# Layer norm behind the expert stages: one token tile normed inside the stage, the other at its end

### What does this kernel compute?

```python
def first_block(x, mem, ...):
    for i in range(DEPTH):                       # DEPTH = 2
        ...                                      # mixer and cross attention
        x = layer_norm(DN_ALPHA * x + mix, ln1_g[i], ln1_b[i])
        y = peer_ffn(x, peer_w_q[i], peer_subkeys[i], peer_u[i], peer_v[i])
        x = layer_norm(DN_ALPHA * x + y, ln2_g[i], ln2_b[i])
    return x

def peer_ffn(x, w_q, subkeys, u_tab, v_tab):     # 8 heads, 16 rows of each table per head and token
        ...                                      # queries, scores, two levels of top 16
        gw = jax.nn.softmax(fv, axis=-1)
        u = u_tab[eid]
        act = jax.nn.gelu(jnp.einsum('nhkd,nd->nhk', u, xb), approximate=False)
        coef = gw * act
        return jnp.einsum('nhk,nhkd->nd', coef, v_tab[eid])
```

### Which lines change?

The norm behind the expert stages becomes a function per tile in four parts: the sum of ALPHA x and the stage's output; statistics and variance; centring and gain; scale and bias. For tile 0 VectorE runs part 0 in step 10 ahead of row product 4, part 1 in step 10 behind the selection for step 11, part 2 in step 11 and part 3 in step 12, each ahead of row product 4. ScalarE takes tile 0's square root behind the coefficients of step 10. For tile 1 all four parts follow step 15. The norm behind the mixers keeps its order. The scratch in `stat` is the same, split by tile.

```diff
@@ -431,41 +431,80 @@
         x_hi, x_lo = over("x_hi", "x_fm", 0, KD, S), over("x_lo", "mix_fm", 0, KD, S)
 
 
-        def dve_layer_norm(i, which, g, b):
-
-            dve.wait_ge(pe_steps, count_of(f"acc {which}{i}"))
+        ln_bn, ln_ag, ln_std = (stat[:, 0:24].rearrange("p (t a b) -> p t a b", t=2, a=2),
+                                stat[:, 24:28].rearrange("p (t b) -> p t b", t=2), stat[:, 28:30])
+
+        def dve_ln_sum(t):
+
+            dve.scalar_tensor_tensor(x_tok[:, t, :], x_tok[:, t, :], ALPHA, acc_rows(t), ALU.mult, ALU.add).then_inc(dve_steps, VE.step())
+
+        def dve_ln_stats(t):
+
+            for h in range(2):
+                dve.bn_stats(ln_bn[:, t, h, :], x_tok[:, t, 512 * h:512 * h + 512]).then_inc(dve_steps, VE.step())
+
+        def dve_ln_centred(t, g):
+
+            dve.scalar_tensor_tensor(x_tok[:, t, :], x_tok[:, t, :], ln_ag[:, t, 0:1], row(g, VE), ALU.subtract, ALU.mult).then_inc(
+                dve_steps, VE.step(f"row {g}"))
+
+        def dve_ln_scaled(t, b, label):
+
+            dve.scalar_tensor_tensor(x_tok[:, t, :], x_tok[:, t, :], ln_std[:, t:t + 1], row(b, VE), ALU.mult, ALU.add).then_inc(
+                dve_steps, VE.step(label))
+
+        def dve_layer_norm(i, g, b):
+
+            dve.wait_ge(pe_steps, count_of(f"acc mix{i}"))
             for t in range(TT):
-                dve.scalar_tensor_tensor(x_tok[:, t, :], x_tok[:, t, :], ALPHA,
-                                                 acc[:, 2 * t:2 * t + 2, :].rearrange("p a b -> p (a b)"), ALU.mult, ALU.add).then_inc(dve_steps, VE.step())
-            dve.wait_ge(dve_steps, VE.n)
-            found[f"acc {which}{i} read"] = (VE.who, VE.n)
-            bn, ag, rstd = stat[:, 0:24].rearrange("p (t a b) -> p t a b", t=2, a=2), stat[:, 24:28].rearrange("p (t b) -> p t b", t=2), stat[:, 28:30]
+                dve_ln_sum(t)
+            dve.wait_ge(dve_steps, VE.n)
+            found[f"acc mix{i} read"] = (VE.who, VE.n)
             for t in range(TT):
-                for h in range(2):
-                    dve.bn_stats(bn[:, t, h, :], x_tok[:, t, 512 * h:512 * h + 512]).then_inc(dve_steps, VE.step())
+                dve_ln_stats(t)
             dve.wait_ge(dve_steps, VE.n)
             for t in range(TT):
-                dve.bn_aggr(ag[:, t, :], bn[:, t, :, :].rearrange("p a b -> p (a b)")).then_inc(dve_steps, VE.step())
-            dve.wait_ge(dve_steps, VE.n)
-            dve.tensor_scalar(rstd, ag[:, :, 1], LN_EPS, None, ALU.add).then_inc(dve_steps, VE.step(f"var {which}{i}"))
-
-            gr, br = row(g, VE), row(b, VE)
+                dve.bn_aggr(ln_ag[:, t, :], ln_bn[:, t, :, :].rearrange("p a b -> p (a b)")).then_inc(dve_steps, VE.step())
+            dve.wait_ge(dve_steps, VE.n)
+            dve.tensor_scalar(ln_std, ln_ag[:, :, 1], LN_EPS, None, ALU.add).then_inc(dve_steps, VE.step(f"var mix{i}"))
             for t in range(TT):
-                dve.scalar_tensor_tensor(x_tok[:, t, :], x_tok[:, t, :], ag[:, t, 0:1], gr, ALU.subtract, ALU.mult).then_inc(
-                    dve_steps, VE.step(f"row {g}"))
-            dve.wait_ge(dve_steps, VE.n)
-            dve.wait_ge(act_steps, count_of(f"std {which}{i}"))
-            dve.reciprocal(rstd, rstd).then_inc(dve_steps, VE.step())
+                dve_ln_centred(t, g)
+            dve.wait_ge(dve_steps, VE.n)
+            dve.wait_ge(act_steps, count_of(f"std mix{i}"))
+            dve.reciprocal(ln_std, ln_std).then_inc(dve_steps, VE.step())
             dve.wait_ge(dve_steps, VE.n)
             for t in range(TT):
-                dve.scalar_tensor_tensor(x_tok[:, t, :], x_tok[:, t, :], rstd[:, t:t + 1], br, ALU.mult, ALU.add).then_inc(
-                    dve_steps, VE.step(f"x {which}{i}.{t}"))
+                dve_ln_scaled(t, b, f"x mix{i}.{t}")
             dve.wait_ge(dve_steps, VE.n)
             found[f"row {b}"] = (VE.who, VE.n)
-            found[f"x {which}{i}"] = (VE.who, VE.n)
-            if which == "peer" and i == DEPTH - 1:
-                for t in range(TT):
-                    found[f"x ffn00.{t}"] = found[f"x {which}{i}.{t}"]
+            found[f"x mix{i}"] = (VE.who, VE.n)
+
+        def dve_peer_ln(i, t, part):
+
+            g, b = f"ln2g{i}", f"ln2b{i}"
+            if part == 0:
+                dve.wait_ge(pe_steps, count_of(f"v used {PR_K * (NJ * i + PR_HEADS * (t + 1)) - 1}"))
+                dve_ln_sum(t)
+                dve.wait_ge(dve_steps, VE.n)
+                found[f"acc peer{i} read"] = (VE.who, VE.n)
+            elif part == 1:
+                dve_ln_stats(t)
+                dve.wait_ge(dve_steps, VE.n)
+                dve.bn_aggr(ln_ag[:, t, :], ln_bn[:, t, :, :].rearrange("p a b -> p (a b)")).then_inc(dve_steps, VE.step())
+                dve.wait_ge(dve_steps, VE.n)
+                dve.tensor_scalar(ln_std[:, t:t + 1], ln_ag[:, t, 1:2], LN_EPS, None, ALU.add).then_inc(dve_steps, VE.step(f"var peer{i}.{t}"))
+            elif part == 2:
+                dve_ln_centred(t, g)
+            else:
+                dve.wait_ge(act_steps, count_of(f"std peer{i}.{t}"))
+                dve.reciprocal(ln_std[:, t:t + 1], ln_std[:, t:t + 1]).then_inc(dve_steps, VE.step())
+                dve.wait_ge(dve_steps, VE.n)
+                dve_ln_scaled(t, b, f"x peer{i}.{t}")
+                dve.wait_ge(dve_steps, VE.n)
+                found[f"row {b}"] = (VE.who, VE.n)
+                found[f"x peer{i}"] = (VE.who, VE.n)
+                if i == DEPTH - 1:
+                    found[f"x ffn00.{t}"] = (VE.who, VE.n)
 
         def act_sqrt(name, v):
             act.sqrt(spare, spare).then_inc(act_steps, AC.step())
@@ -823,7 +862,7 @@
             dve.wait_ge(act_steps, count_of("read m.11"))
             for t in range(TT):
                 dve.tensor_tensor(h_tok[:, t, :], h_tok[:, t, :], o_sig[:, t, :], ALU.mult).then_inc(dve_steps, VE.step("y mlstm"))
-            dve_layer_norm(0, "mix", "ln1g0", "ln1b0")
+            dve_layer_norm(0, "ln1g0", "ln1b0")
 
         a_flat = area(7948, 16)
 
@@ -911,6 +950,8 @@
                     act.wait_ge(dve_steps, count_of(f"dots {i}.{j - 1}"))
                     act.activation(gel[b], dots[b], ACT.Gelu).then_inc(act_steps, AC.step(f"gelu {i}.{j - 1}"))
                     act.wait_ge(dve_steps, count_of(f"coef {i}.{j - 1}"))
+                    if j == PR_HEADS + 3:
+                        act_sqrt(f"peer{i}.0", ln_std[:, 0:1])
                     for k in range(PR_K):
                         g = PR_K * (NJ * i + j - 1) + k
                         if j > 1:
@@ -1012,12 +1053,17 @@
                 dve_dots(i, j, 0, 4)
                 if j:
                     dve_coef(i, j - 1)
+                if PR_HEADS + 2 <= j < PR_HEADS + 5:
+                    dve_peer_ln(i, 0, (0, 2, 3)[j - PR_HEADS - 2])
                 dve_dots(i, j, 4, 8)
                 if j + 1 < NJ:
                     dve_select(i, j + 1)
+                if j == PR_HEADS + 2:
+                    dve_peer_ln(i, 0, 1)
                 dve_dots(i, j, 8, PR_K)
             dve_coef(i, NJ - 1)
-            dve_layer_norm(i, "peer", f"ln2g{i}", f"ln2b{i}")
+            for part in range(4):
+                dve_peer_ln(i, 1, part)
 
         u_table, v_table = (A[n].rearrange("l e d -> (l e) d") for n in ("peer_u", "peer_v"))
 
@@ -1145,7 +1191,7 @@
             for c in range(4):
                 dve.wait_ge(act_steps, count_of(f"read r.gate{c}"))
             dve.tensor_tensor(mix_fm[R, 0:RG_B, :], r_g[R, :, :], gg[R, :, :], ALU.mult).then_inc(dve_steps, VE.step("y rglru"))
-            dve_layer_norm(1, "mix", "ln1g1", "ln1b1")
+            dve_layer_norm(1, "ln1g1", "ln1b1")
 
 
         hn = area(0, TT, D)
@@ -2006,7 +2052,7 @@
                 act_sqrt(f"mix{i}", stat[:, 28:30])
                 x_transposed(f"xp{i}t", AC, x_fm)
                 act_peer(i)
-                act_sqrt(f"peer{i}", stat[:, 28:30])
+                act_sqrt(f"peer{i}.1", ln_std[:, 1:2])
             act_ffn(0, 0)
             act_s5()
             act_ffn(0, 2, ffn_chunks(1, 0)[:EARLY])
```

### What does the profiler show before the change?

How to read it: one execution, slowest core, us unless ns; L and a number is a source line. 1 busy time by engine, 2 the same in 40 slices (tenths; PEclk the granted TensorE clock), 3 DMA queues, 4 the chain that set the end, 5 groups by cost and what they waited for, 6 DMA issues and landing times.

```text
span 3054.2 us, 29765 instructions
## 1 busy us (share of the span) xinstructions
PE 2530.4 (83%) x10910; PEld 1737.0 (57%) x10910; DVE 1679.8 (55%) x3410; ACT 799.8 (26%) x1499; POOL 1062.8 (35%) x1155
## 2 busy tenths in 40 slices
PE   8978777778778986877777778988889989997898
PEld 7847322223324664332222338976759979875797
DVE  0135666676753337766667635647525545464454
ACT  1111221212211412222121124334324343324332
POOL 0002777777772016777777740015300000000000
PEclk9979888998899998888888988998799989998899
DMA  6415999999995349999999973551036545521353
GB/s 226 152 62 204 404 409 409 407 405 403 409 404 195 115 154 399 409 407 408 400 409 403 409 301 124 200 162 53 16 116 193 193 135 190 202 88 42 125 188 116
DMA packets 322209, 766.87 MB, mean 251 GB/s; under 512 B 22064, under 2 KB 172496, under 8 KB 322064
## 3 DMA queue, kind: packets, MB, share of 16 engines
q0 software_dynamic: 150208, 546.77, 45.5%
q1 hardware_dynamic: 170576, 217.69, 21.9%
q10 hardware_dynamic: 1280, 0.50, 0.1%
HBM read 763.83 MB, written 1.05 MB: 250 GB/s over the span
## 4 chain that ended last, share of the span: by engine, by line
PE 53%; DVE 15%; DMA 14%; POOL 10%; issue 6%; ACT 2%; ACTq 0%; DVEq 0%; POOLq 0%
PE ps L267 29%; PE acc L267 23%; DMA arena<-in_peer_u,arena 13%; POOL arena L1029 9%; DVE arena L994 2%; DMA arena<-in_peer_v,arena 1%; DVE arena L925 1%; DVE arena L931 1%; DVE arena L927 1%; DVE arena L929 1%; DVE arena L923 1%; PE ps L325 1%; DVE arena L957 1%; DVE arena L961 0%; DVE arena L963 0%
## 5 line engine op out<-in xcount | busy, mean ns | idle before, releaser
L267 PE MATMUL acc<-arena 128*128 128x512 f32 (+2 forms) x2362 | 1044.9, 598 | 331.6 <-ACT arena L918 278.9
L267 PEld LDWEIGHTS acc<-arena 128*128 128x128 f32 x2362 | 464.1, 206 | 908.4 <-issue 579.7
L1029 POOL DMA_INDIRECT arena<-in_peer_u,arena x512 | 487.2, 952 | 420.2 <-DVE arena L967 242.1
L1029 POOL DMA_INDIRECT arena<-in_peer_v,arena x512 | 482.0, 941 | 207.1 <-issue 126.6
L299 DVE TENSOR_TENSOR lo_ring<-ring,hi_ring 128x2048 fp32r<-128x2048 f32 x132 | 302.0, 2289 | 329.7 <-ACT hi_ring L291 329.4
L994 DVE CUSTOM_DVE_ANT_0 arena<-arena,ps 128x1024 f32<-128x1024 f32 x256 | 306.7, 1219 | 214.3 <-DMA arena<-in_peer_u,arena 213.7
L994 DVE CUSTOM_DVE_ANT_0 arena<-arena,acc 128x1024 f32<-128x1024 f32 x256 | 305.6, 1219 | 191.6 <-DMA arena<-in_peer_u,arena 190.7
L267 PE MATMUL ps<-x_hi,hi_ring 128*128 128x256 f32 x1408 | 401.5, 285 | 11.1 <-DVE x_lo L1210 11.1
L267 PE MATMUL ps<-x_hi,lo_ring 128*128 128x256 f32 x1408 | 400.2, 284 | 0.0
L267 PE MATMUL ps<-x_lo,hi_ring 128*128 128x256 f32 x1408 | 398.0, 283 | 0.0
L291 ACT CAST hi_ring<-ring 128x2048 fp32r<-128x2048 f32 x132 | 250.6, 1900 | 435.8 <-PE ps L267 333.7
(11 more groups left out here) (341 smaller groups left out, 2249.1 us busy)
## 6 DMA issues: line engine op xcount, KB each, us to landing
ring<-in_ffn_w SPq DMA_DIRECT2D x132, 1024.0 KB, 5.4
ring<-in_peer_w_q SPq DMA_DIRECT2D x16, 1024.0 KB, 5.4
ring<-in_mlstm_w_in SPq DMA_DIRECT2D x12, 1024.0 KB, 5.2
arena<-in_peer_u,arena POOLq DMA_INDIRECT x512, 8.9
arena<-in_peer_v,arena POOLq DMA_INDIRECT x512, 8.6
ring<-in_cv_w_in SPq DMA_DIRECT2D x8, 1024.0 KB, 5.5
ring<-in_rglru_w_in SPq DMA_DIRECT2D x8, 768.0 KB, 4.8
ring<-in_w_out SPq DMA_DIRECT2D x5, 1024.0 KB, 4.9
```

The source lines that it names most:

```text
L267: return pe.matmul(o, l, r, start=first, stop=last)
L1029: pool.indirect_dma_start(ring_[:, g % slots, :], None, table, bass.IndirectOffsetOnAxis(ix[j % 4][:, k:k + 1].bitcast(U32), 0), element_o ...
```

### How long did it take before?

| | us |
|---|---|
| median of 3 runs | 3051.56 (3043.96 to 3056.59) |
| the profiled execution, its own time | 3055.92 |
| its span in the trace | 3054.2 |
| TensorE busy | 2530.4 (83%) |
| VectorE busy | 1679.8 (55%) |
| ScalarE busy | 799.8 (26%) |
| GpSimd busy | 1062.8 (35%) |
| norm after stage 1, first instruction to last | 1822.71 to 1833.21 |
| one pass of centring or scaling, one tile | 1.24 |
| aggregation, both tiles | 0.28 |

### What was expected?

Bounds: row gathers on full DMA engines inside each expert stage, a serial VectorE norm tail at its end. Savings of 5.0 us behind stage 0 and 2.5 behind stage 1 sum to 7.5 us: 3044 us, range 3035 to 3053.

### What happened to the run time?

About level: a run takes 0.22% less time than it did.

The changed kernel takes 3046.21 us (median), the kernel before, run beside it, 3054.41 us: ratio 0.9978, 95% interval 0.9969 to 0.9987, so 6.7 us faster (4.0 to 9.5), 0.22%. The profiled execution of the changed kernel took 3043.58 us, its span is 3041.8 us.

What follows compares the result with a forecast made beforehand.

Steps and rivals of the forecast that it cites:

- 5.0 us come off behind stage 0: End of stage 0: TensorE's transposes wait for the whole norm, so moving tile 0's half saves 5.0 us of 10.5.
- only 2.5 us come off behind stage 1: End of stage 1: ScalarE's two casts, 3.68 us, precede its squares, which end near 1831.9 instead of 1834.4; saves 2.5 us.
- 0 to 1 us lost inside the stages: Steps 10 to 12: 5 us more VectorE work per stage fits idle time, DMA engines stay fed; 0 to 1 us lost.
- The strongest way to a slower kernel: Both stages: later selection or diagonals starve gathers in three steps by 2 to 3 us each, ending near 3058 us.
- The sum: Whole kernel: the savings behind stages 0 and 1 together, 7.5 us or 0.25%, giving 3044 us.
- the gain lies within 0.5%: Whole kernel: time the same within 0.5%, chance 0.84, against 0.13 faster and 0.03 slower.

### Why was the prediction nearly right, and where one step missed?

**The cause of the 6.7 us.** Two norms at the ends of expert stages, on which TensorE waits, were cut from two tiles to one, and the tile taken out was put where the DMA engines set the pace (their share is 1.02 to 1.03 there, and the kernel before with a copy of the moved work added took 1.0001 times its time). The norm of one tile takes 5.6 us instead of 10.5. With the change behind the first stage alone the kernel took 3048.12 us (3.7 faster, interval 0.9 to 6.4), with the change behind the second alone 3049.97 us (3.4 faster, 0.6 to 6.1); the sum, 7.1 us, agrees with the 6.7 us of both together, as far as these intervals tell.

**Step "5.0 us come off behind stage 0": right up to the transposes, wrong behind them.** The prediction moved half of a norm of 10.5 us off the end of the stage and booked all 5.0 us. TensorE's idle time before the transposes fell from 10.66 to 5.73 us, 4.93 us. But the prediction took for granted that what starts 5 us sooner also runs as fast as before. In the two profiled executions the stretch from the norm behind stage 0 to the norm behind the next mixer took 129.4 us instead of 132.2, so only 2.8 us were left there. TensorE's granted clock is the reason. In the changed kernel it fell from 2.4 to 1.2 GHz at 954.4 us, 4.8 us after the last product, and came back only at 964.6 us, 4.5 us into the next products. Those 128 products took 30.09 us instead of 27.84, which leaves 4.93 − 2.25 = 2.7 of the 2.8 us. With unread matmuls in TensorE's wait the clock stayed full and they took 27.84 us, in a kernel otherwise identical. That kernel took 3042.54 us against 3046.21, 0.9966 against 0.9978 of the kernel before; these intervals overlap (0.9955 to 0.9978 and 0.9969 to 0.9987), so it is the traces that show the cause, not the times.

The Trainium skill, in "TensorE: Matmul & The Clock Gate", section "HAM oscillation — how this bites in real kernels", takes the penalty of throttled time as that time times (1 − 1.2/2.4), one half. By that rule 4.5 us cost an estimated 2.25 us. The trace agrees: 30.09 − 27.84 = 2.25.

**How much of this loss belongs to the change is open.** The loss isn't peculiar to the short norm: the kernel with only stage 1 changed, and so the old norm behind stage 0, also had its half clock last 4.0 us into the products, which took 29.80 us. Leave aside the two kernels with unread matmuls. Of the three traces with the norm of both tiles behind stage 0, one shows the loss and two (27.84 us) don't; both traces with the norm of one tile there show it (30.09, 29.55). The stretch from the norm behind stage 0 to the norm behind the next mixer averages 132.6 us over the three and 129.0 over the two, 3.6 us less. With 2.8 us behind stage 1 that gives 6.4 us, close to the 6.7 us timed. With unread matmuls in TensorE's waits of both kernels the same stretch differs by 5.2 us, and the change is worth 8.1 us by the traces and 7.9 by the times. A shorter wait has less room to hide a half clock, which fits, but five traces don't settle how often either kernel loses, and the times don't separate 8 from 6.7 us.

**Step "only 2.5 us come off behind stage 1": right, measured 2.8.** From the first sum to the first FFN product it is 20.87 us instead of 23.66. The rest of the 4.9 us was not won, as the next consumer is ScalarE: its two casts, 3.68 us, end at 1820.1, when tile 1 had been ready since 1818.9, and the squares follow at once. The prediction counted 11.7 − 2.5 = 9.2 us from the first sum to the end of the squares; it was 8.9, since both tiles are ready when the casts end and the two squares take 2.2 us in a row; in the kernel before they began at 1832.05 and 1833.24, right behind VectorE's two scalings, and took 2.3. The clock took nothing here: both kernels began their FFN products at half clock and had it for 4.6 us (before) and 4.3 us (changed), so the difference stayed 2.8.

**Step "0 to 1 us lost inside the stages": right.** With a copy of the moved work added to the kernel before, and the norms at the ends of its stages left whole, the time was 3054.30 us, ratio 1.0001, whose interval (0.9988 to 1.0014) leaves up to 4 us either way; the traces are finer. The DMA share around the moved parts is 1.02 to 1.03, as it was. Over the traces of all seven kernels, the two above and five variants of them, the stretch up to the sum behind stage 0 averages 731.5 us with the work in it and 731.2 without; up to the sum behind stage 1, 733.1 and 733.0. Single traces scatter more than that, from 730.6 to 732.5 and from 731.7 to 734.6 us. In the changed kernel VectorE was busy 30.5 of 40 us in the window with the first two parts, so it kept slack. The extra table load took 1.28 us on ScalarE, in time in which it waited for VectorE anyway. The Trainium skill has 1283 ns for a load ("ScalarE activation tables: per-element evaluation and per-set limits", section "What a function is on this engine"), and the trace agrees. The strongest way to a slower kernel, gathers starved by late selections, did not occur: it wanted 2 to 3 us in each of three steps, 6 us and more per stage.

**The sum.** Forecast 7.5 us, timed 6.7 (4.0 to 9.5); forecast 3044 us, measured 3046.21. The forecast was taken from a baseline of 3051.56 us; beside the changed kernel the kernel before took 3054.41, and from there 7.5 us give 3046.9. The interval of the gain doesn't tell the forecast 7.5 us from the 5.6 us that the two profiled executions show at the two norms, so the nearness of the sum is no proof of its first term. That the gain lies within 0.5% was rightly called the likeliest.

### What carries over to other kernels?

Work that ends a stage serially is worth moving into a stretch where another resource is full, and its cost there can be tested by itself: add a copy of it and leave the end of the stage as it is. Count the gain at the next consumer, as here casts of another engine left 2.8 of 4.9 us. Where TensorE waits for it, read the granted clock on both sides of the wait before booking the whole shortening: a short wait may bring the work into the half clock that the wait itself caused.

### What did the runs show of the hardware?

The half clock outlasted the wait that brought it on. In the changed kernel TensorE worked again from 955.33 us, but the clock came back at 964.6; in the kernel before work began at 966.43 and the clock came back at 970.3. Where it fell was not fixed either: 4.8 us behind the last product in the changed kernel, 4.3 in the kernel before, 2.4 in the kernel with only stage 1 changed, where it then stayed at half until 972.0. The Trainium skill's advice in "TensorE: Matmul & The Clock Gate", section "Why this matters for your kernels", is to leave no long idle gaps of TensorE between bursts of matmuls. The run with the gap behind stage 0 filled agrees: granted clock 1.00 throughout, and the 16 transposes took 1.97 us instead of 3.67.

Filling a gap is no use if a later gap brings the half clock back: behind stage 1 the fill kept the transposes fast, TensorE then idled 5.83 us, and the clock was at half (mean 0.66 over 10 us) in the first FFN products.

The same clock also differs in code that is the same. The changed kernel reached the first norm 5.6 us sooner (218.7 against 224.3 us), ahead of anything that the change touches. One window there, and a row of 40 matmuls that reaches into it, of the kernel before and then of the changed kernel:

```profile
144.53 17.03 PE L267 MATMUL ps<-arena 4*128 4x256 f32 x40
150.00:175.00 25.00, 21.97 (x81) 14.73 (x81) 9.34 (x28) 8.81 (x25) 1.08 (x4) 0.64 0.01 1
```

```profile
143.49 12.52 PE L267 MATMUL ps<-arena 4*128 4x256 f32 x40
150.00:175.00 25.00, 19.18 (x89) 14.41 (x88) 13.99 (x51) 9.43 (x26) 1.07 (x4) 0.80 0.01 1
```

The granted clock was 0.64 against 0.80 there, and the 40 matmuls took 17.03 us against 12.52, 4.5 of the 5.6 us. In both kernels the clock fell in the midst of this row, without a wait in front of it, but about 3 us into it in the kernel before and 9 us in the changed kernel. What decides it was not tried. A comparison of two single traces has to be cut at points that both kernels share, such as the first instruction of each norm, or such a stretch is taken for the change.
